# A decoder step's opening: low parts multiplied three steps late, own buffers for the third weight tile, full transposes, 5 fillers

**Profile.** How to read it: one execution, slowest core, us unless ns; L and a number is a source line. 1 busy time by engine, 2 the same in 40 slices (tenths; PEclk the granted TensorE clock), 3 DMA queues, 4 the chain that set the end, 5 groups by cost and what they waited for, 6 DMA issues and landing times.

```text
span 2535.5 us, 47216 instructions
## 1 busy us (share of the span) xinstructions
PE 2480.9 (98%) x20177; PEld 2426.7 (96%) x20177; DVE 1606.8 (63%) x2324; ACT 996.4 (39%) x1576; POOL 154.0 (6%) x184
## 2 busy tenths in 40 slices
PE   6999999999999999999999999999999999999998
PEld 6979999999999988999999999999999999999997
DVE  6157777777767624688777777777777533333476
ACT  5344343434333422364444444444444421212245
POOL 1111111111000130000000000000000000000000
PEclk9999999999999999999999999999999999999998
DMA  4413333333332442333333433333343643333353
GB/s 141 115 52 93 109 100 109 103 99 106 109 93 80 134 124 77 117 118 117 122 120 109 132 119 109 117 122 121 109 131 103 228 159 105 126 105 113 118 180 114
DMA packets 304909, 295.28 MB, mean 116 GB/s; under 512 B 8728, under 2 KB 278408, under 8 KB 304200
## 3 DMA queue, kind: packets, MB, share of 16 engines
q1 hardware_dynamic: 297392, 270.95, 34.1%
q0 software_dynamic: 7344, 21.80, 2.9%
HBM read 263.27 MB, written 29.45 MB: 115 GB/s over the span
## 4 chain that ended last, share of the span: by engine, by line
PE 92%; DVE 4%; ACT 3%; issue 1%; DMA 0%; SPq 0%; DVEq 0%; ACTq 0%
PE acc L1866 48%; PE acc L1434 29%; PE b L1866 5%; PE b L1418 2%; PE acc L1461 1%; PE b L1587 1%; PE b L1704 1%; PE b L1760 1%; PE b L1608 1%; PE b L1780 1%; PE b L1676 0%; ACT wh L843 0%; DVE wl L1962 0%; DMA stg<-hid_dram 0%; PE b L1605 0%
## 5 line engine op out<-in xcount | busy, mean ns | idle before, releaser
L1434 PE MATMUL acc<-xh,wh 128*128 128x260 f32 (+2 forms) x2144 | 454.3, 293 | 5.7 <-DVE wl L1962 3.7
L1434 PE MATMUL acc<-xl,wh 128*128 128x260 f32 (+2 forms) x2144 | 436.2, 285 | 0.0
L1434 PE MATMUL acc<-xh,wl 128*128 128x260 f32 (+2 forms) x2144 | 435.8, 285 | 0.0
L1272 ACT ACTIVATE ph<-pair 128x1024 fp32r<-128x1024 f32 x252 | 267.3, 1061 | 414.4 <-PE acc L1866 406.0
L2476 DVE TENSOR_TENSOR pl<-pair,ph 128x1024 fp32r<-128x1024 f32 x252 | 308.6, 1225 | 159.6 <-ACT ph L1272 159.6
L1866 PE MATMUL acc<-hh,dh 128*128 128x260 f32 (+2 forms) x1408 | 398.8, 283 | 5.1 <-DVE hl L2610 3.5
L1866 PE MATMUL acc<-hl,dh 128*128 128x260 f32 (+2 forms) x1408 | 397.5, 282 | 0.0
L1866 PE MATMUL acc<-hh,dl 128*128 128x260 f32 (+2 forms) x1408 | 397.4, 282 | 0.0
L1434 PEld LDWEIGHTS acc<-xh,wh 128*128 128x128 f32 (+1 forms) x2144 | 333.9, 189 | 17.5 <-issue 9.8
L1434 PEld LDWEIGHTS acc<-xh,wl 128*128 128x128 f32 (+1 forms) x2144 | 333.1, 189 | 0.0
L1434 PEld LDWEIGHTS acc<-xl,wh 128*128 128x128 f32 (+1 forms) x2144 | 333.0, 189 | 0.0
(11 more groups left out here) (455 smaller groups left out, 4459.0 us busy)
## 6 DMA issues: line engine op xcount, KB each, us to landing
draw<-in_w_down_dram SPq DMA_DIRECT2D x40, 1408.0 KB, 6.7
raw<-in_w_in_dram SPq DMA_DIRECT2D x52, 1024.0 KB, 5.5
pair<-in_w_gate_dram SPq DMA_DIRECT2D x42, 1024.0 KB, 5.8
pair<-in_w_up_dram SPq DMA_DIRECT2D x42, 1024.0 KB, 5.0
raw<-in_w_out_dram SPq DMA_DIRECT2D x16, 1024.0 KB, 5.7
hid_dram<-hid SPq DMA_DIRECT2D x22, 520.0 KB, 3.2
stg<-hid_dram SPq DMA_DIRECT2D x44, 260.0 KB, 6.8
sacc<-x_dram SPq DMA_DIRECT2D x6, 1040.0 KB, 7.5
```

Of the source, the lines that this page charges most:

```text
L1272: act.activation(ph[n % 3][:, :, :], block_of(q, i), ACT.Copy).then_inc(sem("h_split"), 1)
L1434: ins = mm(acc[0:rows, t.odd, half, 0:n_], a, b[:, kx0 + k, lo + half * n_:lo + half * n_ + n_], start=(k == 0 and n == 0), stop=(k == kt ...
```

**Old kernel.**

| | before |
|---|---|
| median of 3 runs | 2537.31 us (2536.43 to 2541.05) |
| the profiled execution's own time | 2536.95 us |
| its span | 2535.5 us |
| TensorE matmuls busy | 2480.9 us, 98% |
| VectorE busy | 1606.8 us, 63% |
| ScalarE busy | 996.4 us, 39% |
| first transposes of x | start at 21.42 us |
| fillers (line 1446, 40 records) | 23.96 us, for 5.98 us |
| first matmul of the two products | 30.48 us |
| TensorE busy and granted clock, 60 to 65 us | 4.18 us, 1.00 |
| TensorE busy and granted clock, 65 to 70 us | 2.12 us, 0.76 |

**Computes.**

```python
x = layer_norm(jnp.concatenate([meta, x_prompt], axis=1), ln_in_g, ln_in_b)
xs = layer_norm(x_sample, ln_in_g, ln_in_b)
...
z = h @ w_in            # (rows x 2048) @ (2048 x 6728)
q, k, v, qi, wi, ki, hq, hf, hi, hg = jnp.split(z, split_points(), axis=-1)
...
x = layer_norm(ALPHA * x + mix, ln1_g[l], ln1_b[l])
x = layer_norm(ALPHA * x + swiglu(x, w_gate[l], w_up[l], w_down[l]), ln2_g[l], ln2_b[l])
```

**Patch.**

- `two_products` waits for the high parts of both tiles only, and multiplies the low part of the weights three blocks late (LAG), in a loop that runs three steps longer.
- VectorE makes the low parts of the first two tiles in halves of 1024 columns, after blocks 0 and 2 of x; ScalarE makes the second tile's high part after block 0.
- The third tile has its own buffers for both parts (w2h, w2l). ScalarE makes the high part ahead of block 10, VectorE the low part after block 12.
- The block of 24 rows (meta tokens and samples) is filled to 128 rows: 8 rows of the prompt by one more small load, 32 zero rows by GpSimd, 64 by VectorE. It is turned as 128 x 128.
- The fillers are 5, not 20.
- A semaphore between memsets and their readers (`rows_clear`) is dropped; its five waits and increments are left out of the diff below.

```diff
--- before.py
+++ after.py
@@ -34,6 +34,7 @@
 KH = KD // 2
+LAG = 3
 NQ = 2 * FF // (2 * P)
@@ -257,11 +258,13 @@
     xtok = at("xtok", [P, NB, D], F32, O_SACC)
-    xtok_s = at("xtok_s", [R0, D], F32, O_ATT)
+    xtok_s = at("xtok_s", [P, D], F32, O_ATT)
     r0 = Region(R_START, TOP - R_START)
...
     mv = r0.take("mv", [P, 5, 4])
+    w2h = at("w2h", [P, 2048], F32R, O_ATT + 8192)
+    w2l = at("w2l", [P, 2048], F32R, R_START + 24000)
     lnt = r0.take("lnt", [P, 2, NT])
@@ -435,6 +438,14 @@
+    def high_of(s):
+
+        return w2h if s.reg is None and s.const == 2 else wh[:, s.odd, :]
+
+    def low_of(s):
+
+        return w2l if s.reg is None and s.const == 2 else wl[:, s.odd, :]
+
     def mts(s):
@@ -543,6 +554,7 @@
         sp.dma_start(xtok_s[M0:S0, :], meta_tokens).then_inc(sem("x_in4"), 16)
+        sp.dma_start(xtok_s[R0:SUB, :], x_prompt[0, 0:SUB - R0, :]).then_inc(sem("x_in4"), 16)
         for c in range(NB):
@@ -710,6 +722,7 @@
         pool.dma_start(pt_i[:, 1, :], page_table).then_inc(sem("pt_in"), 16)
+        ch(pool.memset(xtok_s[SUB:2 * SUB, :], 0.0))
         ch(pool.memset(ones[:], 1.0))
@@ -836,11 +849,11 @@
             act.wait_ge(sem(f"w_in{s.odd}"), (s.half() + 1).times(16).v)
-            if used is None and (s.reg is not None or s.const >= 2):
+            if used is None and (s.reg is not None or s.const >= 3):
                 used = mts(s - 2)
...
                 act.wait_ge(sem("mm"), used.v)
-            act.activation(wh[:, s.odd, :], raw[:, s.odd, :], ACT.Copy).then_inc(sem("h_split"), 1)
+            act.activation(high_of(s)[:, :], raw[:, s.odd, :], ACT.Copy).then_inc(sem("h_split"), 1)
@@ -875,8 +888,11 @@
         split(At(0))
-        split(At(1))
         for k in range(KD):
+            if k == 1:
+                split(At(1))
+            if k == 10:
+                split(At(2))
             if k % 2:
@@ -895,7 +911,6 @@
         act.wait_ge(sem("x_turned"), KD)
-        split(At(2))
         act.wait_ge(sem("mm"), 1)
@@ -1428,7 +1440,7 @@
                 at_ = k * width + sub * P
-                a_h, a_l = (w[:, s.odd, at_:at_ + rows] for w in (wh, wl))
+                a_h, a_l = (w[:, at_:at_ + rows] for w in (high_of(s), low_of(s)))
                 for n, (a, b) in enumerate(((a_h, x[0]), (a_h, x[1]), (a_l, x[0]))):
@@ -1447,21 +1459,30 @@
-            pe.wait_ge(sem("l_split"), (s + 2).v)
-            if t.const >= 2:
-                for i in range(2):
-                    pe.wait_ge(sem(f"acc_read{(t + i).odd}"), (t + i).half().v)
-            for k in range(KD):
-                before(k)
-                for i in range(2):
-                    s_, t_ = s + i, t + i
-                    a_h, a_l = (w[:, s_.odd, k * P:k * P + P] for w in (wh, wl))
-                    for n, (a, b) in enumerate(((a_h, X[0]), (a_h, X[1]), (a_l, X[0]))):
-                        for half in range(2):
-                            ins = mm(acc[:, t_.odd, half, 0:LIVE], a, b[:, k, S0 + half * LIVE:S0 + half * LIVE + LIVE],
-                                     start=(k == 0 and n == 0), stop=(k == KD - 1 and n == 2))
-                    if k == KD - 1:
-                        ins.then_inc(sem("mm"), 1)
+            def one(i, k, n):
+                a = (wh, wh, wl)[n][:, (s + i).odd, k * P:k * P + P]
+                for half in range(2):
+                    cols = slice(S0 + half * LIVE, S0 + half * LIVE + LIVE)
+                    ins = mm(acc[:, (t + i).odd, half, 0:LIVE], a, X[n % 2][:, k, cols],
+                             start=(k == 0 and n == 0), stop=(k == KD - 1 and n == 2))
+                return ins
+
+            pe.wait_ge(sem("h_split"), (s + 2).v)
+            for k in range(KD + LAG):
+                if k < KD:
+                    before(k)
+                    for i in range(2):
+                        one(i, k, 0)
+                        one(i, k, 1)
+                if k == LAG:
+                    pe.wait_ge(sem("low_half"), 2)
+                if k == LAG + KH:
+                    pe.wait_ge(sem("l_split"), (s + 2).v)
+                if k >= LAG:
+                    for i in range(2):
+                        ins = one(i, k - LAG, 2)
+                        if k == KD + LAG - 1:
+                            ins.then_inc(sem("mm"), 1)
@@ -1482,11 +1503,11 @@
                 turn(real[k % 2][:, c * P:c * P + P], xtok[:, c, k * P:k * P + P])
-            turn(small[k % 2][:, 0:R0], xtok_s[:, k * P:k * P + P]).then_inc(sem("x_turned"), 1)
+            turn(small[k % 2][:, 0:P], xtok_s[:, k * P:k * P + P]).then_inc(sem("x_turned"), 1)
...
         x_turn(1)
-        keep_awake(acc[:, 1, 1, 0:P], 20)
+        keep_awake(acc[:, 1, 1, 0:P], 5)
@@ -1959,13 +1978,22 @@
             dve.wait_ge(sem("h_split"), (s + 1).v)
-            V.tensor_tensor(wl[:, s.odd, 0:n], raw[:, s.odd, 0:n], fr(wh[:, s.odd, 0:n]), ALU.subtract)\
+            V.tensor_tensor(low_of(s)[:, 0:n], raw[:, s.odd, 0:n], fr(high_of(s)[:, 0:n]), ALU.subtract)\
                 .then_inc(sem("l_split"), 1)
...
+        def split_half(s, j):
+
+            if j == 0:
+                dve.wait_ge(sem("h_split"), (s + 1).v)
+            cols = slice(1024 * j, 1024 * j + 1024)
+            V.tensor_tensor(wl[:, s.odd, cols], raw[:, s.odd, cols], fr(wh[:, s.odd, cols]), ALU.subtract)\
+                .then_inc(sem(("low_half", "l_split")[j]), 1)
+
+        V.memset(xtok_s[2 * SUB:P, :], 0.0)
         for c in (NB, 0, 1, 2, 3):
             n, src = (R0, xtok_s) if c == NB else (P, xtok[:, c, :])
-            dve.wait_ge(sem(f"x_in{c}"), 32 if c == NB else 16)
+            dve.wait_ge(sem(f"x_in{c}"), 48 if c == NB else 16)
             for q in range(4):
@@ -2004,12 +2032,14 @@
                 V.tensor_scalar(lnt[:, 0, 0:R0], b5[:, 0:R0], g, b, ALU.mult, ALU.add).then_inc(sem("x_lin0"), 1)
-            if k == 0:
-                split(At(0))
-                split(At(1))
             dve.wait_ge(sem("xh_ready"), k + 1)
             V.tensor_tensor(xl[:, k, :], lnt[:, k % 2, :], fr(xh[:, k, :]), ALU.subtract).then_inc(sem("xl_ready"), 1)
-        for i in range(2, 5):
+            if k in (0, 2):
+                split_half(At(0), k // 2)
+                split_half(At(1), k // 2)
+            if k == 12:
+                split(At(2))
+        for i in range(3, 5):
             split(At(i), KD * 72 if i == 4 else 2048)
...
```

More of the change, by code:

```diff
@@ L1035, in turned @@
             act.activation(ketok[:, 0:4, :], b6[:, :].rearrange("p (c v) -> p c v", c=4), ACT.Copy)
-            act.wait_ge(sem("rows_clear"), 1)
             act.activation(itok[0:R0, 4, :], b5[0:R0, 0:P], ACT.Copy)
@@ L1122, in kv_rows @@
             act.wait_ge(sem("kv_turned"), 4 * g + 2 * j + 2)
-            if j == 1:
-                act.wait_ge(sem("rows_clear"), 1 + g % 2)
             act.activation(dst[0:R0, 4, :], b7[0:R0, 0:P], ACT.Copy).then_inc(sem("kv_tok"), 1)
@@ L1697, in pv @@
             pe.wait_ge(sem("kv_tok"), min(16, 4 * g + 4 + (0, 2, 4, 4)[i]))
-            if n == 0:
-                pe.wait_ge(sem("rows_clear"), 2)
             if n == 11:
@@ L2214, in _ @@
                 V.memset(ke[:, S0:R0], 0.0)
-                V.memset(vtok[0][:, 4, :], 0.0).then_inc(sem("rows_clear"), 1)
+                V.memset(vtok[0][:, 4, :], 0.0)
             for i in IDX_BLOCKS[j]:
@@ L2320, in _ @@
                         V.memset(vtok[1][:, 4, :], 0.0)
-                        V.memset(pTm[:, :], 0.0).then_inc(sem("rows_clear"), 1)
+                        V.memset(pTm[:, :], 0.0)
                 else:
```

**After the run.** Run time stayed within half a per cent, down by 0.26%.

| | before | changed |
|---|---|---|
| median, timed side by side | 2538.46 us | 2532.76 us |
| ratio of the two, 95% interval | | 0.9974 (0.9965 to 0.9983) |
| the same kernel timed again, 5 rounds | 2537.63 us | 2532.63 us, 0.9979 (0.9970 to 0.9988) |
| the profiled execution's own time | 2536.95 us | 2531.18 us |
| its span | 2535.5 us | 2529.7 us |

The change makes the kernel faster by 0.26%, 6.6 us by the ratio (4.3 to 8.9). The forecast was 2531.8 us, 2529.5 to 2535.0, with 0.56 on faster by over 0.2%; that line of 0.2% lies inside both intervals, so it isn't settled on which side the gain is. One of the eleven executions of the changed kernel took 9531.62 us, with no cause on record, and the ratio leaves it out.

A forecast was written before the change was run, and what follows sets the result against it. TensorE was taken to bound the kernel (98% busy). The third product, effectively begun at 69.5 us, would start at 64.0: 5.5 us saved, the rest shifting unchanged. Forecast 2531.8 us, range 2529.5 to 2535.0.

The forecast's parts named there:

- The hole and the slow start: Behind the opening pair of products: hole and 1.6 us of slow matmuls go; third product at 64.0 against effective 69.5, 5.5 us.
- The new limit in the pair: In the opening pair: with filled rows the chain between VectorE and ScalarE takes over, 4.09 us a pair of steps against 4.48.
- The last low part of x: At the end of the opening pair: last xl ready at about 60.6, then 24 late matmuls end at 63.5.
- the third split in VectorE's queue: In the opening pair: splitting the third weight tile adds 1.3 us before the last xl.
- the read of the accumulator: Between the pair and the third product: ScalarE's read of the first accumulator, formerly hidden by the hole, takes 0.6 us.
- The early start buys almost nothing.: In the opening pair: first product starts at 26.8 instead of 30.5, yet the late matmuls end only at 63.5.
- Filled rows: At the pair's small transposes: TensorE's 0.17 us idle at each 24-row transpose goes; it needs about 2.07 us a step.
- The shift by the third small load: In the opening: the added third small load shifts the work by about 0.35 us.
- The clock with few fillers: Before the first products: fewer fillers are harmless if TensorE's clock rises near 27 us; first steps' gaps absorb 2 us delay.
- the feared slow first products: First 96 matmuls: gaps keep the clock lower, 11.5 us more, ending at 2542 us; chance of slower overall 0.03.
- The rest shifts unchanged: After the third product's start: the rest of the kernel moves earlier unchanged, carrying the 5.5 us to the end.

**Why the prediction was right.**

The main cause: the hole behind the first two products is closed. Before, the third weight tile was split only when the first of these two was done: the third product started 4.29 us later, TensorE stood idle for 3.71 of them, and the next 24 matmuls took 4.53 us instead of 3.11. With buffers of its own the tile is split while the pair runs; 0.75 us is left, 0.61 of it idle. These two are 4.96 of the 5.83 us by which a mark shortly behind, ScalarE's read of the fifth product, moved; by TensorE's idle time they are 4.5. The kernel before with these buffers alone moved the mark by 4.21 us and measured 2534.77 us beside 2538.51; the changed kernel without them took 2535.72 us beside 2532.63 us with them. The share by time is less certain than by rows: the same kernel without them had measured 2534.05 us at first. What the buffers leave, 2.27 of the 6.48 us counted from the first transposes to the mark, is in the main the fewer fillers: with 20 again 1.46 us was lost, with the low parts made first again 0.28, with 24-row transposes again 0.35 (one execution each).

- **The hole and the slow start**, predicted as 5.5 us with the third product at 64.0. It started at 63.46, and the mark moved by 5.83. The 63.59 us at which the prediction lets the two products end is the end of the first one; TensorE worked until 64.17. The slow start was put at 1.6 us and measured 1.42 against the full-pace start of the same 24 matmuls (1.6 had taken 120 ns a matmul, which a product reaches only behind its first ones). Right.
- **The new limit in the pair**, predicted as the chain between VectorE and ScalarE at 4.09 us for two blocks, block 4 at 34.75. Measured 3.98 us and 34.49, with TensorE level at 1.99 us a block. The last low part of x was predicted for 60.6, though the terms named for it (34.75, five and a half times 4.09, and 1.3) add up to 58.5: the way of the last block from the read of its transposes to its low part is in the sum without being named. That way took 2.45 us (57.23 to 59.68), so the low part was ready at 59.68 and the pair's first product ended at 62.71 (predicted 63.5). The steps behind it held: the third split in VectorE's queue, put at 1.3 us, cost 1.17 (from the first transposes the pair takes 40.64 us with it, 39.47 without), and the read of the accumulator, put at 0.6 us, took 0.61.
- **"The early start buys almost nothing."** Mis-sized. With 20 fillers again the pair started 2.9 us later and the mark came 1.46 us later. The prediction followed the first product, but the transposes queue behind the fillers too, and VectorE waited 1.36 us for one. The late low parts do buy almost nothing: without them 0.28 us was lost. They let VectorE's work on x run 2.19 us earlier but cost 1.91 us at the end, as 12 more matmuls follow the last block and ScalarE's read of the accumulator is no longer hidden.
- **Filled rows**, predicted to let TensorE's step fall to 2.07 us. It fell to 1.99 (the 0.17 us of idle time at each small transpose is gone), level with the chain. With 24-row transposes again it was 2.24 us and TensorE set the end of the pair, but only 0.35 us was lost, as the idle time mostly replaced waits for x. The Trainium skill, "TensorE: Matmul & The Clock Gate", section "LDWEIGHTS (loading the stationary operand)", says that a weight load's time depends on its columns and not on its rows. The trace agrees: 0.13 us for 24 x 128, 0.14 for 128 x 128. So filling the rows costs the weight load nothing.
- **The shift by the third small load**, predicted as 0.35 us, was 0.65 us and more: VectorE's first statistics began at 5.60 us instead of 4.88, released by that load, and the first transposes at 22.07 instead of 21.42. (In a second profile of the changed kernel they began at 23.07, but there VectorE also waited 1.01 us for a later load of x.) This term was too small, and the faster pace of the pair, 0.11 us for two blocks, made up for it; that the sum came so near is in part luck.
- **The clock with few fillers.** It was forecast to come up near 27 us. In this profile it was earlier: the fillers' ten records took 1.72 us, where they took 2.04 to 2.50 in the other runs with 5 fillers. Four transposes took 0.65 us at 27.00, 1.06 at 23.19, and the first product ran at 120 ns a matmul. So the feared slow first products did not come, with a wait of 1.0 us behind the fillers. In the one execution in which the low parts were made first, the wait was 2.3 us and the first products ran at about 215 ns a matmul; that the wait was the reason is likely and not shown apart.
- **The rest shifts unchanged**: true of the work, not of a single execution, as the last section shows.

**What to carry to other kernels.**

When the engine that bounds a kernel stands still at one place, price the hole together with the slow matmuls behind it, and first look whether a spare buffer lets the next operand be prepared during the work before; here two spare tiles gave most of the gain, and the reordering of passes beside them next to nothing. Work that is put off to start sooner must be paid at the end, where it also uncovered a read that had been hidden. After such a change name the chain that sets the pace next: savings on the old limit (filled rows, fewer fillers) are then worth only what is left above the new one. Fillers delay all that stands behind them in their engine's queue, not only the product that they are meant for.

**What the runs showed of the hardware.**

The same changed kernel took 79.96 and 79.97 us from its first transposes to the mark in two profiles, yet the spans were 2529.7 and 2535.7 us. 1.0 us lies before the first transposes; most of the rest comes at a few later places where the granted clock falls in one execution and not in the other. From 900 to 980 us, in the first profile and then in the second (stretch, its length, busy us and count of TensorE, its weight loads, VectorE, ScalarE and GpSimd; then the granted clock, DMA share and GB/s):

```profile
900.00:920.00 20.00, 19.99 (x147) 16.07 (x145) 6.07 (x13) 5.67 (x14) 7.79 (x7) 1.00 0.52 158
...
960.00:980.00 20.00, 19.82 (x138) 17.03 (x136) 3.59 (x13) 3.00 (x11) 0.00 (x0) 0.91 0.16 53
```

```profile
900.00:920.00 20.00, 20.00 (x126) 17.04 (x126) 4.26 (x8) 5.28 (x12) 8.50 (x8) 0.83 0.29 83
...
960.00:980.00 20.00, 19.99 (x146) 16.22 (x147) 5.29 (x10) 5.35 (x13) 1.89 (x2) 1.00 0.27 80
```

At 1.00 TensorE gets 147 matmuls done in 20 us there, at 0.83 126. Between these two profiles such steps are 1.1 to 1.8 us each, in both directions. They go with the scatter of single times by 0.1% and more (2529.54 to 2537.23 us in eleven executions of the changed kernel), and are why a gain of 6 us is better read from a mark close behind the change. The cost of one and the same hole varied as well: the 24 matmuls behind it took 4.53 us in the kernel before, and 4.67 and 5.57 us in two profiles of the changed kernel with its own buffers undone, with a granted clock of 0.76, 0.68 and 0.55 from 65 to 70 us. The Trainium skill, "TensorE: Matmul & The Clock Gate", section "What's actually happening", says that the number of slow matmuls differs from run to run for the same kernel; the last two, which are of one kernel, agree.
